# Setup, first opening and scan block of a two-layer hybrid model put in a new order, with sums of squares in column groups

**Profiler page.** How to read it: one execution, slowest core, us unless ns; L and a number is a source line. 1 busy time by engine, 2 the same in 40 slices (tenths; PEclk the granted TensorE clock), 3 DMA queues, 4 the chain that set the end, 5 groups by cost and what they waited for, 6 DMA issues and landing times. The chain is left out here.

```text
span 2607.9 us, 48902 instructions
## 1 busy us (share of the span) xinstructions
PE 2477.2 (95%) x19049; PEld 2317.3 (89%) x19049; DVE 1664.5 (64%) x2866; ACT 1040.8 (40%) x1681; POOL 15.3 (1%) x45
## 2 busy tenths in 40 slices
PE   6999999899898899999999999998989979999998
PEld 4998999898776899899999999988988669999997
DVE  7772783564665788268478538637557567865854
ACT  4441452332363355235355325424135435532532
POOL 0000000000000000000000000000000000000000
PEclk9999999999999999999999999999989989999999
DMA  7346336521222223643232553463121322232331
GB/s 257 90 137 208 121 88 194 169 74 53 63 76 93 80 67 90 216 137 96 79 92 81 155 175 97 135 217 109 47 68 50 113 85 73 74 98 78 90 98 60
DMA packets 398241, 285.66 MB, mean 110 GB/s; under 512 B 18273, under 2 KB 396439, under 8 KB 397702
## 3 DMA queue, kind: packets, MB, share of 16 engines
q1 hardware_dynamic: 397676, 283.36, 35.7%
q10 hardware_dynamic: 410, 0.18, 0.0%
HBM read 271.71 MB, written 11.79 MB: 109 GB/s over the span
## 5 line engine op out<-in xcount | busy, mean ns | idle before, releaser
L347 PE MATMUL PS<-f_xH,f_wqH 128*128 128x288 f32 x2224 | 659.2, 296 | 3.3 <-issue 3.0
L347 PE MATMUL PS<-f_xL,f_wqH 128*128 128x288 f32 x2224 | 656.1, 295 | 0.0
L347 PE MATMUL PS<-f_xH,f_wqL 128*128 128x288 f32 x2224 | 654.0, 294 | 0.0
L347 PEld LDWEIGHTS PS<-f_xH,f_wqH 128*128 128x128 f32 x2224 | 416.7, 187 | 6.3 <-issue 5.4
L347 PEld LDWEIGHTS PS<-f_xH,f_wqL 128*128 128x128 f32 x2224 | 418.8, 188 | 0.0
L347 PEld LDWEIGHTS PS<-f_xL,f_wqH 128*128 128x128 f32 x2224 | 417.5, 188 | 0.0
L347 PE MATMUL PS<-f_actH,f_wqH 128*128 128x288 f32 x1408 | 323.7, 301 | 1.3 <-DVE f_wqL L964 1.3
L347 PE MATMUL PS<-f_actH,f_wqL 128*128 128x288 f32 x1408 | 315.3, 295 | 0.0
L347 PE MATMUL PS<-f_actL,f_wqH 128*128 128x288 f32 x1408 | 315.2, 295 | 0.0
L723 DVE SCALAR_TENSOR_TENSOR xT<-PS,modT,xT 128x288 f32<-128x288 f32 (+1 forms) x80 | 41.4, 517 | 366.8 <-PE PS L347 366.8
L347 PEld LDWEIGHTS PS<-f_actH,f_wqH 128*128 128x128 f32 x1408 | 230.1, 189 | 27.0 <-issue 25.0
(11 more groups left out here) (504 smaller groups left out, 4494.6 us busy)
## 6 DMA issues: line engine op xcount, KB each, us to landing
wslot<-in_ffn_w_in SPq DMA_DIRECT2D x176, 512.0 KB, 4.9
masks<-in_w_mod SPq DMA_DIRECT2D x42, 1536.0 KB, 6.7
wslot<-in_ffn_w_out SPq DMA_DIRECT2D x64, 384.0 KB, 4.0
wslot<-in_w_in SPq DMA_DIRECT2D x44, 512.0 KB, 4.7
wslot<-in_ffn_w_out SPq DMA_DIRECT2D x64, 320.0 KB, 3.3
setup<-in_w_mod SPq DMA_DIRECT2D x6, 1536.0 KB, 12.6
wslot<-in_w_out SPq DMA_DIRECT2D x16, 512.0 KB, 4.5
dec<-in_cache_attn_k SPq DMA_DIRECT2D x16, 384.0 KB, 3.9
```

Source lines behind the costliest of these rows:

```text
L347: ins = e.matmul(outs[j], w, x_hl[j][part], start=(start and w is wh and part == 0), stop=(stop and w is wl), skip_group_check=True)
```

**Starting point.**

| | before |
|---|---|
| time, median of 3 runs | 2622.85 us (2611.56 to 2630.21) |
| the profiled execution | 2609.64 us, span 2607.9 us |
| mean granted TensorE clock | 0.979 |
| TensorE busy | 2477.2 us (95%) |
| VectorE busy | 1664.5 us (64%) |
| ScalarE busy | 1040.8 us (40%) |
| setup and first opening, 0 to 70 us: TensorE busy | 47.38 us |
| first scan block, 800 to 870 us: TensorE busy | 54.80 us |

**Reference program.**

```python
def run_trunk(x, c, st_ssd, ...):
    for l in range(DEPTH):                                  # DEPTH = 2, D_MODEL = 1024
        mod = (jax.nn.silu(c) @ lp['w_mod'] + lp['b_mod']).reshape(c.shape[0], ADALN_MODS, 1, D_MODEL)
        h = modulate(rmsnorm(x, lp['norm_w'][0]), mod[:, 0], mod[:, 1])
        x = x + FFN_RES * mod[:, 2] * swiglu(h, lp['ffn1_w_in'], lp['ffn1_w_out'])
        h = modulate(rmsnorm(x, lp['norm_w'][1]), mod[:, 3], mod[:, 4])
        mix, new = token_mixers(h, ...)                     # scan heads, gated linear attention, dilated attention
        x = x + mod[:, 5] * mix
        h = modulate(rmsnorm(x, lp['norm_w'][2]), mod[:, 6], mod[:, 7])
        x = x + FFN_RES * mod[:, 8] * swiglu(h, lp['ffn2_w_in'], lp['ffn2_w_out'])
    return rmsnorm(x, norm_f), ...

def ssd_chunked(x, dt, A, Bm, Cm, h0):                      # 6 heads of 64, 2 groups, state of 128
    cum = jnp.cumsum(dtc * A.reshape(G, R), axis=2)
    decay = jnp.exp(jnp.where(causal, cumT[..., :, None] - cumT[..., None, :], -jnp.inf))
    xdt = xc * dtc[..., None]
    cb = jnp.einsum('bcqgn,bcsgn->bcgqs', Cc, Bc)
    y_diag = jnp.einsum('bcgrqs,bcsgrp->bcqgrp', cb[:, :, :, None] * decay, xdt)
    to_end = jnp.exp(cum[:, :, -1:] - cum)
    s_local = jnp.einsum('bcsgn,bcsgrp->bcgrpn', Bc, xdt * to_end[..., None])
    h_last, h_in = lax.scan(step, h0, ...)                  # dec * h + s, chunk by chunk
    y_off = jnp.einsum('bcqgn,bcgrpn->bcqgrp', Cc, h_in) * jnp.exp(cum)[..., None]
    return (y_diag + y_off).reshape(Bsz, L, H, P), h_last.reshape(Bsz, H, P, N)
```

```python
y = y + lp['ssd_d'][:, None] * xs;  y = y * silu(z);  y = rmsnorm(y in 2 groups, lp['ssd_norm_w'])
mix = jnp.concatenate([y, o, att], axis=-1) @ lp['w_out']   # o: gated linear attention, att: dilated attention
```

**Change tried.** In the setup, each square tile is multiplied by only 32 columns of ones, and tiles 0 to 7 go to four column groups in turn, so four partial sums stand in four groups of 32 partitions; ScalarE keeps them, and one product with the full ones per half adds them up (32 times each, hence the scale `1.0 / D / CW`). Modulation products, their kept rows and their turned tiles are interleaved with this, and `mrow` moves to other memory. Both halves of the split of the first unit come before the modulation's last steps on VectorE, and the second unit's high part is made in the setup, its low part right after the first half's tiles in the opening.

In the scan block the loops over ten steps are cut after the fourth and the rest is written out in another order. ScalarE and not VectorE keeps the turned probabilities, the first output weights are split during the block, the eighth step's values, the updates of the states and the copies for the output projection stand elsewhere, and the second half's sum of squares of y goes to the next block. The high and low parts of the output weights trade places in memory. The diff, cut to its core (the lines removed from the three loops of the scan block are those of the kernel before):

```diff
-        out_w = [[place(f"out_w{m}{n}", (OUT_W if m == 0 else U_END_AT) + i * SLOT, [P, SLOT], F32R)
+        out_w = [[place(f"out_w{m}{n}", (U_END_AT if m == 0 else OUT_W) + i * SLOT, [P, SLOT], F32R)
                   for m in range(2)] for i, n in enumerate("HL")]
...
+                def keep_rows(m):
+                    e.wait_ge(sem("wm_used"), m + 1)
+                    keep_mod_rows(e, mrow[:, m, :], 6 + m % 2).then_inc(sem("mrow_ready"), 1)
+
                 for d in range(DT):
                     e.wait_ge(s_xp, d + 1)
                     e.wait_ge(s_xs, d + 1)
                     e.activation(xsq[:, d, :], xT[:, d, :], ACT.Square).then_inc(sem("squares"), 1)
+                    if d == DT // 2 - 1:
+                        keep_rows(0)
+                for m in range(1, 4):
+                    keep_rows(m)
+                e.wait_ge(sem("part_sums"), 1)
+                for h in range(2):
+                    e.activation(half(xsq[:, 0, :], h), PS[:, 2 + h, 0:HALF], ACT.Copy).then_inc(sem("part_sums_kept"), 1)
+                keep_rows(4)
                 e.wait_ge(sem("eps_ready"), 1)
                 e.wait_ge(sem("sumsq"), 1)
-                e.activation(halves(rms[:]), bank2(2), ACT.Sqrt, scale=1.0 / D, bias=epsc[:]).then_inc(sem("root"), 1)
-                for m in range(N_SETUP_MODS):
-                    e.wait_ge(sem("wm_used"), m + 1)
-                    keep_mod_rows(e, mrow[:, m, :], 6 + m % 2).then_inc(sem("mrow_ready"), 1)
+                e.activation(halves(rms[:]), bank2(2), ACT.Sqrt, scale=1.0 / D / CW, bias=epsc[:]).then_inc(sem("root"), 1)
                 next_hi(e, ffn_opening(0)[0])
+                keep_rows(5)
+                next_hi(e, ffn_opening(0)[1])
 
...
-                for m in range(2):
+                for m in range(4):
                     products_of(m)
+                e.wait_ge(s_xp, DT)
                 e.wait_ge(sem("squares"), DT)
                 for h in range(2):
                     for d in range(DT):
-                        ins = e.matmul(PS[:, 2 + h, 0:HALF], ones[:], half(xsq[:, d, :], h), start=(d == 0), stop=(d == DT - 1))
-                ins.then_inc(sem("sumsq"), 1)
+                        g = d % (P // CW)
+                        ins = e.matmul(PS[g * CW:(g + 1) * CW, 2 + h, 0:HALF], ones[:, 0:CW], half(xsq[:, d, :], h),
+                                       start=(d < P // CW), stop=(d >= DT - P // CW), skip_group_check=True)
+                ins.then_inc(sem("part_sums"), 1)
+                products_of(4)
                 e.wait_ge(sem("params_loaded"), 16 * 8 * DEPTH)
                 for lay in range(DEPTH):
                     o = lay * (N_PROW + CONV * CT)
...
                     ins = e.transpose(PS[:, 5, o + N_PROW:o + N_PROW + CONV * CT], prow[0:CONV * CT, 2 * lay + 1, :],
                                       ident[0:CONV * CT, 0:CONV * CT])
                 ins.then_inc(sem("params_turned"), 1)
-                for m in range(2, N_SETUP_MODS):
-                    products_of(m)
-
-                e.wait_ge(s_xp, DT)
-                e.wait_ge(sem("mrow_ready"), N_SETUP_MODS)
+                e.wait_ge(sem("part_sums_kept"), 2)
+                for h in range(2):
+                    ins = e.matmul(PS[:, 2 + h, 0:HALF], ones[:], half(xsq[:, 0, :], h), start=True, stop=True)
+                ins.then_inc(sem("sumsq"), 1)
                 e.wait_ge(sem("sumsel_ready"), 1)
-                for t in range(SETUP_TILES):
-                    ins = e.matmul(PS[:, 0, t * NSEQ:(t + 1) * NSEQ], mrow[:, t // MODC, (t % MODC) * P:(t % MODC + 1) * P],
-                                   sumsel[:], start=True, stop=True)
-                ins.then_inc(sem("mods_turned"), 1)
+
+                def turn_rows(m):
+                    e.wait_ge(sem("mrow_ready"), m + 1)
+                    for t in range(m * MODC, (m + 1) * MODC):
+                        ins = e.matmul(PS[:, 0, t * NSEQ:(t + 1) * NSEQ], mrow[:, m, (t % MODC) * P:(t % MODC + 1) * P],
+                                       sumsel[:], start=True, stop=True)
+                    return ins
+
+                for m in range(4):
+                    turn_rows(m)
+                products_of(5)
+                turn_rows(4)
+                turn_rows(5).then_inc(sem("mods_turned"), 1)
...
+                next_lo(e, ffn_opening(0)[0])
...
-                next_lo(e, ffn_opening(0)[0])
...
-                        if not pending:
-                            next_hi(e, opening_units[1])
...
+                        else:
+                            next_lo(e, opening_units[1])
...
-                        if not pending:
-                            next_lo(e, opening_units[1])
...
-                        if 2 * p + 1 == NKB + 1:
+                        if 2 * p + 2 < NK:
                             e.wait_ge(sem("cbm_ready"), 2 * p + 3)
...
+                    for k in range(NKB):
                         p, g = divmod(k, 2)
...
+                        for b in KEYS_AT[k]:
                             turn_keys(b)
                             if b >= 1:
                                 scores(b - 1)
                             if g == 1 and b == KEYS_AT[k][0]:
                                 segments(k + 1)
...
+                        if g == 0:
+                            turn_x(p + 1)
                             segments(k + 1)
...
+                        else:
                             outputs(p)
...
+                            local(p)
+
+                    scores(NB - 1)
+                    turn_x(3)
+                    segments(5)
+                    scores_of_new()
+                    segments(6)
+                    outputs(2)
+                    local(2)
+                    for j in range(NJ):
+                        turn_p(j)
+                    segments(7)
+                    turn_x(4)
+                    turn_h0(0)
+                    turn_h0(1)
+
+                    values_of_new()
+                    values(VALUES_AT[7])
+                    segments(8)
+                    outputs(3)
+                    for b in range(NB):
+                        if 2 <= b + 1 < NB:
+                            turn_h0(b + 1)
+                        old_state_out(3, b)
+
+                    values(VALUES_AT[8])
+                    segments(9)
+                    new_states(0)
+                    turn_o()
+                    outputs(4)
+                    local(4)
...
-                    e.wait_ge(sem("y_summed"), NP_)
-                    e.wait_ge(sem("y_kept"), NP_)
-                    y_sums(1)
...
-                    for k in range(NK):
+                    for k in range(NKB + 2):
...
+                    exps(6)
+                    for j in range(NJ):
+                        e.wait_ge(sem("dec_neg_max"), 1)
+                        e.activation(Sd[:, j, :], Sd[:, j, :], ACT.Exp, scale=-1.0, bias=nmaxd[:, j:j + 1],
+                                     accum_out=rsumd[:, j:j + 1]).then_inc(sem("dec_exps"), 1)
+                    e.wait_ge(sem("dec_pt_zero"), 1)
+                    for j in range(NJ):
+                        e.wait_ge(sem("dec_pt_turned"), j + 1)
+                        for m in range(2):
+                            e.activation(PTd[:, j, 2 * m * P:2 * (m + 1) * P]
+                                         .rearrange("p (n r e) -> p n r e", n=8, r=2)[:, :, m, :],
+                                         PS[:, j, 0:PAST].rearrange("p (n r e) -> p n r e", n=8, r=2)[:, :, m, :], ACT.Copy)
+                        e.activation(PTd[0:TS, j, PNEW:PNEW + P], PS[0:TS, j, PAST:PAST + P], ACT.Copy)\
+                            .then_inc(sem("dec_pt_kept"), 1)
+                    exps(7)
+                    keep_h0(0)
+                    keep_h0(1)
+                    squares(2)
+                    exps(8)
+                    e.wait_ge(sem("v_used"), 1)
+                    out_hi(e, u_out)
+                    for b in range(2, NB):
+                        keep_h0(b)
+                    exps(9)
+                    squares(3)
                     e.preload_act_table(ACT.Sqrt)
...
+                    e.wait_ge(sem("v_used"), 2)
+                    e.wait_ge(sem("k_stored"), 16 * NTT)
+                    e.wait_ge(sem("rows_stored"), 32)
+                    for kt in READY[:2]:
+                        e.activation(mix_tile(0, kt), mix[:, kt, :], ACT.Copy).then_inc(sem("mix_hi"), 1)
                     e.wait_ge(sem("dec_o_turned"), 1)
                     for h2 in range(2):
                         r = slice(h2 * AD, (h2 + 1) * AD)
                         e.activation(aqT[r, :, SEQ:T].rearrange("p j (b i) -> p j b i", i=NI),
                                      PS[r, 1, 0:SI].rearrange("p (j b i) -> p j b i", j=NJ, i=16)
                                      [:, :, :, h2 * NI:(h2 + 1) * NI], ACT.Copy).then_inc(sem("dec_o_kept"), 1)
+                    e.wait_ge(sem("dec_o_kept"), 2)
```

(139 more changed lines are left out.)

56 lines of the change are left out of this document (removed).

**After the run.** The edit saved 1.4% of the run time.

The kernel after takes 2583.71 us (median of 4 runs, 2578.55 to 2587.54), the kernel before in the same rounds 2621.47 us (2611.56 to 2630.21): a ratio of 0.9856 with a 95% interval of 0.9816 to 0.9895, so 37.8 us less. A second set of runs gave 2583.36 us against 2617.41 us, ratio 0.9868 (0.9847 to 0.9889), 34.6 us less. Gains in us are everywhere taken from the ratio and the median of before; the two medians of the second set alone are 34.1 us apart.

A forecast was written before the change was run, and what follows sets the result against it. TensorE was taken as busy except where it waits for short VectorE and ScalarE chains; 6.3 (setup) + 3 (opening) + 12 (two scan blocks) + 1 (clock) = 22 us, from 2622.85 to about 2601 us, range 2586 to 2618 us.

The forecast's parts named there:

- the three places: Where TensorE waits for short VectorE and ScalarE chains: setup with the first feed-forward opening, and each layer's scan block.
- the waits that were named: VectorE's 6.29 us for turned rows, TensorE's 4.1 us for the second unit's low part and 6.95 us at the boundary.
- Setup: Modulation rows turned early, so VectorE's own chain sets the setup's end at 44.1 us, 6.3 us earlier.
- Opening: First feed-forward opening: the second unit's low part is made earlier; of TensorE's 4.1 us wait, 3 us go.
- Scan block, end: State updates and weight split leave the block's end: 4.5 us per layer, less 1 us for sums moved on.
- Scan block, middle: Earlier part of the scan block, where decode copies move to ScalarE: 2.5 us less per layer.
- Clock: TensorE's granted clock falls less after shorter idle times, which may add 1 us of gain.
- The way to a slower end: Scan block: an early wait on ScalarE holds TensorE 8 us more per layer; the kernel takes 2629 us.

**Why the prediction was wrong in size.**

The forecast was 22 us: 6.3 in the setup, 3 in the opening, 6 per layer in the scan block, and 1 us in all for a clock that falls less. The change brought 37.8 us in the first comparison, to 2583.7 us, just below the range of 2586 to 2618 us, and 34.6 us in the second. The whole change was profiled in two executions, one in each comparison, here called the first and the second profile. The way, the three places and the waits that were named were right; the sizes of the scan block's middle and of the clock were not.

- **Setup, 6.3 us forecast.** VectorE's chain of masks, inverse and low weights was to set the end, at 44.1 us, and it does. With the setup alone the kernel gained 8.9 us (5.2 to 12.6), its trace shows that chain's end at 44.07 us, the first feed-forward product 6.1 us earlier and 1.1 us off the opening. In the first profile of the whole change the chain ended at 44.76 us, with 0.86 us of wait for a high part whose weights landed late, and the first product came 5.4 us earlier. This term holds.
- **Opening, 3 us forecast.** The earlier split of the second unit brought 5.7 us (33.3 to 27.6 us). I doubted that the 4 us wait for its low part would go in full, because of the second half's tiles; TensorE was then busy for the whole stretch, so that doubt was wrong, and 2.0 us came from the clock.
- **Scan block, end, 4.5 - 1 us per layer forecast.** Measured 4.7 us, from the turning of the old states to the first product of the output projection (38.2 to 33.5 us), of it 3.7 us idle time. Near. In the first profile, with its low clock in that part, it was only 0.3 us. With the end put back in its old order the block took 7.0 us more, and 12.3 us of the kernel's gain were gone.
- **Scan block, middle, 2.5 us per layer forecast.** This step failed. The part up to the turning of the old states brought 7.6 us per layer (56.1 to 48.5 us), 4.1 us less idle time and 3.5 us less busy time for the same products. I had named only the copies of the probabilities that move to ScalarE. In the trace of before, the turning of the samples' probabilities stood on TensorE behind segment sums that waited 1.7 us for VectorE's gating, which itself came behind the state's update; earlier segment sums had waited 1.2 us for ScalarE, and the turning of the old states behind it waited 1.0 us for VectorE's copies. These short waits were in the trace and not in my sum. With the turning and the copies put back in their old place, only 3.0 of the 7.6 us came back, and the waits of 1.7 and 1.2 us did not: they went with the rest of the new order, such as VectorE's gating ahead of the state's update, which no run undid alone.
- **Clock, 1 us in all forecast.** This step failed too, and it is the larger. In the old block TensorE is busy 77.9 us, in the new one 73.4 us, for the same products: 4.5 us per layer, 8.9 us in all, and 2.3 us more in the opening (30.23 to 27.95 us). (3.5 of the 4.5 us lie in the 7.6 us of the middle, and 1.0 us in the 4.7 us of the end.) This holds for four of the six passes of the new block in the traces; in the two of the first profile TensorE was busy 79.4 us. I had treated the low clock as a remainder, though the trace of before showed a granted clock of 0.72 from 812 to 822.8 us and 0.83 from 843 to 853 us:

```profile
812.00:822.80 10.80, 8.01 (x47) 6.41 (x47) 7.75 (x24) 3.41 (x15) 0.00 (x0) 0.72 0.01 2
843.00:853.00 10.00, 8.68 (x51) 5.68 (x52) 5.57 (x18) 3.19 (x7) 0.00 (x0) 0.83 0.09 25
```

The main cause of the gain is the scan block: its new order alone made the kernel 23.0 us faster (18.6 to 27.5), 12.3 us per layer in the trace, of which 7.8 us are idle time of TensorE and 4.5 us low clock. Two parts of it were undone one at a time. With the turning of the probabilities and the copies that keep them put back in their old place, the block took 90.9 us and not 82.0, and 14.4 us of the kernel's gain were gone, although only 2.7 us per block were idle time; the other 6.2 us were products at the low clock, 3.2 us of them directly behind the wait that came back, the others mostly in a later low stretch of a kind that the two blocks of the first profile show without that wait. With the block's end put back, 12.3 us of the gain were gone. The difference between the two is within the noise, so which carries more is open. The setup and the opening brought 13.3 us (8.9 to 18.1).

The way to a slower end that the prediction named, an early wait on ScalarE that holds TensorE by 8 us per layer, shows only as 0.3 us (TensorE waits once for an old state that ScalarE keeps behind its 1.9 us copy of weights).

The Trainium skill, "TensorE: Matmul & The Clock Gate", Part 1 (the clock gate and its oscillation in real kernels), describes a half-rate and a full-rate state of the array, and says that waits between groups of products cost a return to half rate on top of the waits. The traces agree: directly behind a wait of 2.6 us a group of 48 small products took 2.79 us and not 1.52 us. Part 1 also says that the number of slow products at a kernel's start varies from run to run. Here the middle of a kernel varies too: two of the four new blocks in the traces of the whole change had a granted clock of 0.76 from the old states' turning to the output projection, and two 0.90.

What stays open: why the clock fell in that part of both scan blocks of the first profile and of neither in the second, although the part ahead of it was alike to 0.04 us of busy time in the first layer. Nor was it tried how the middle's gain divides between the order on TensorE, the order on VectorE and the engine that keeps the probabilities, or what the exchanged places of the output weights in memory and the sum of squares that moved to the next block do by themselves.

**What to carry to other kernels.**

Where TensorE is 95% busy, list every wait of a microsecond in the stretch that changes, not only the largest: the part with waits of 1.7, 1.2 and 1.0 us gave 7.6 us per layer, the end with its 7 us stall at the boundary 4.7 us. Price an idle microsecond in such a stretch at more than a microsecond, by reading the same products at both clocks; here 2.7 us of waiting per block cost 8.9 us in the trace and 7.2 us (about 4 to 10.5) on the average of the timed runs. And compare stages of two traces by busy time of the same products, since two single spans can differ by 7 us in a stretch that nobody changed.

**What the runs showed of the hardware.**

- Where TensorE's clock falls between its two levels, 2.4 and 1.2 GHz, is not fixed by the program alone: in three executions the untouched stretch of 2035 products ahead of the first scan block took 266.1, 273.3 and 271.6 us, at a granted clock of 0.96, 0.93 and 0.94.
- The old scan block repeated to 0.1 us in six passes of three kernels (94.3 to 94.4 us), low clock and all, while the new one took 82.0 to 82.2 us in four passes and 86.4 and 87.0 us in two.
- Behind a wait of 2.6 us in a stretch at full clock TensorE's products were slow: 48 small ones took 2.79 us and not 1.52 us. A low stretch also came without such a wait: in the first profile of the whole change TensorE was busy 32.74 us for products of 26.77 us.
- Sums over partitions in four column groups of 32 took 2.15 us for the work of 8.03 us, both at a granted clock of 1.00; the two products that add up the groups took 1.24 us.
